# Sample rows of two input projections: four column groups of 256 columns over half of the contraction each, with a sum on VectorE

## The chip, the cores and the metric

The kernel runs on one NeuronCore of a Trainium2 chip. The metric is device time in microseconds (us), the median of several runs. TensorE (PE) multiplies matrices and writes to PSUM; ScalarE (ACT), VectorE (DVE) and GpSimd (POOL) work on elements; SyncE (SP) issues the DMAs here. In the profile PEld is the loading of TensorE's stationary operand, which can overlap matmuls.

## What is computed

One inference step of a two-layer decoder on 512 prompt tokens (SEQ) and 32 sample tokens (8 sequences of 4, NS), width 1024. Layer A is dilated window attention, layer B native sparse attention. Each layer begins with one projection of the normalised input; queries and keys are then normalised per head of 64, rotated, and used as matrices with the head dimension on partitions.

```python
def project_a(h, w_in, q_gain, k_gain, pos):
    u = jnp.einsum('ntd,de->nte', h, w_in)
    qkv = u[..., :QKV_A].reshape(N, T, 3, N_GROUPS_A, HEADS_A, HEAD_DIM)
    z = u[..., QKV_A:]
    q = rope(rms_norm(qkv[:, :, 0], q_gain), pos)
    k = rope(rms_norm(qkv[:, :, 1], k_gain), pos)
    return q, k, qkv[:, :, 2], z
...
def project_b(h, w_in, q_gain, k_gain, pos):
    u = jnp.einsum('ntd,de->nte', h, w_in)
    q = rms_norm(u[..., :WIDTH_B].reshape(N, T, HEADS_B, HEAD_DIM), q_gain)
    kv = u[..., WIDTH_B:o1].reshape(N, T, N_KV_B, KV_HEADS_B, HEAD_DIM)
    gates = jax.nn.sigmoid(u[..., o1:o1 + 3 * HEADS_B].reshape(N, T, 3, HEADS_B))
    z = u[..., o1 + 3 * HEADS_B:]
```

The layer's result is x + W_out(mixer(x) * silu(z)). All numbers are 32-bit floats.

## The kernel before

The program is a row of stages; each stage has one instruction list per engine, ordered by semaphores, and ends with a barrier of all engines (`Stage.block`). The stages touched are the two projections (`project_a_stage`, `project_b_stage`) and the starts of the stages behind them that pick up the sample rows.

A projection walks over column groups of up to 512 weight columns, c = 0 to 9 in A (queries 0-2, keys 3-5, values 6-8, gate z 9) and c = 0 to 7 in B (queries 0-1, three key/value pairs 2-4, 48 gate columns 5, z 6-7). For each c it takes four prompt tiles of 128 tokens (t = 0 to 3) and the sample tile of 32 tokens (t = 4): one unit each. A prompt unit is eight matmuls of 128x512, one for each chunk k of the contraction of 1024 (L444 in A, L1299 in B). A sample unit has only 32 rows, so the 512 columns are split in four parts of 128, and each part is written to its own 32 PSUM partitions: for each k four matmuls of 32 rows by 128 columns (L440, L1296). The result is a tile of 128 partitions (part j on partitions 32j to 32j+31) by 128 columns. B's column group 5 is an exception: its sample unit is one 32x48 product.

Three PSUM banks (U) take turns; a unit's matmuls wait until the unit three before it has left its bank. For queries and keys ScalarE squares the bank (L463, L1327), VectorE sums the squares per head (`first`: L503, L1385), GpSimd forms 1/sqrt (L482, L1355), VectorE scales and rotates together with GpSimd (`second`: L511 to L522 and L1396 to L1418; POOL L492, L1367). VectorE's list is first(i), second(i-1), first(i+1) and so on. Three units later TensorE transposes the rotated tile (`turn`: L429 in A, L1270 to L1276 in B) and ScalarE copies it out (`evacuate`: L455, L1313, L1316). Values are copied, z goes through SiLU (L471, L1339, L1341); the last unit of each projection is a sample unit of z. SP loads the next weights once a column group is done and stores keys and values; a sample key unit is stored in four pieces of 128 columns.

Behind A, `sample_a_stage` turns the sample gates `T.z` (L847). Behind B, `prepare_sample_b_stage` turns `T_z` (L1973) and multiplies the compression weights with a position table (L1982).

Of the kernel before, what the change touches and what calls it, by code (L numbers as in the profile page):

```python
# [335 lines left out]
def project_a_stage(S, hT, W, QK, V, Z):  # L336
# [5 lines left out]
    for c in range(10):  # L342
        for t in range(TILES + 1):
# [3 lines left out]
            u.R, u.H = P, (HA // 4 if u.s else HA)  # L347
# [3 lines left out]
            if u.qk:  # L351
                n_qk += 1
            else:
                n_lin += 1
            units.append(u)
    qk_units = [u for u in units if u.qk]
    with ExitStack() as ctx:
# [10 lines left out]
        swapped = sb("swapped", [P, 2, WA])  # L368
        rot = sb("rotated", [P, 4, WA])
        s_w = [S.lasting_sem(f"pa_w{i}") for i in range(2)]  # L370
        s_gains, s_tabs = S.sem("pa_gains"), S.sem("pa_tabs")
        s_u, s_lin, s_sq, s_ss, s_ms, s_rstd = (S.sem("pa_" + n) for n in ("u", "lin", "sq", "ss", "ms", "rstd"))
        s_n, s_st, s_sw, s_rot, s_tr, s_ev = (S.sem("pa_" + n) for n in ("n", "st", "sw", "rot", "tr", "ev"))
# [3 lines left out]
        for u in qk_units:  # L377
            if u.c >= 3:
                stored = u.t == TILES or u.g or u.t == TILES - 1
                if stored:  # L380
                    n_kout[u.i % 4] += 64 if u.s else 16
                    kout_at[u.i] = n_kout[u.i % 4]
# [12 lines left out]
        with S.block() as block:  # L395
            @block.sync
            def _(sp):
                for i, name in enumerate(("a_q_norm", "a_k_norm")):
                    sp.dma_start(gains[:, i, :], A[name].broadcast_to((P, DH))).then_inc(s_gains, 16)
                for c in range(10):  # L400
# [4 lines left out]
                    for u in units[5 * c:5 * c + 5]:  # L405
                        if u.i in kout_at and u.qk:
                            sp.wait_ge(s_rot, u.i + 1)
                            if u.s:
                                for j in range(4):
                                    sp.dma_start(dest(u, 0)[:, :, j * P:(j + 1) * P],  # L410
                                                 rot[j * NS:(j + 1) * NS, u.i % 4, 0:P]).then_inc(s_kout[u.i % 4], 16)
                            else:
                                sp.dma_start(dest(u, 0), rot[:, u.i % 4, :]).then_inc(s_kout[u.i % 4], 16)
                        if 6 <= c < 9 and (u.s or u.g or u.t == TILES - 1):
                            sp.wait_ge(s_lin, u.i + 1)
# [5 lines left out]
            def _(pe):  # L421
                ident = S.const("ident")

                def turn(u):
# [3 lines left out]
                    for j in range(u.W // P):  # L428
                        ins = nc.tensor.transpose(T[u.i % 2][:, j * P:(j + 1) * P], rot[:, u.i % 4, j * P:(j + 1) * P], ident)  # L429
                    ins.then_inc(s_tr, 1)  # L430
                for u in units:
                    if u.t == 0:
                        pe.wait_ge(s_w[u.c % 2], 16 * (u.c // 2 + 1))
                    if u.v >= 3:
                        old = units[u.v - 3]
                        pe.wait_ge(s_n if old.qk else s_lin, old.i + 1)
                    for k in range(KC):
                        if u.s:
                            for j in range(4):
                                ins = nc.tensor.matmul(U[u.v % 3][j * NS:(j + 1) * NS, 0:P], hT[:, k, SEQ:TOK],  # L440
                                                       W[:, u.c % 2, k, j * P:(j + 1) * P], start=(k == 0), stop=(k == KC - 1),
# [9 lines left out]
            def _(act):  # L451
                def evacuate(u):
                    act.wait_ge(s_tr, u.i + 1)
                    R = rows_of(u.t)
                    nc.scalar.activation(QK[:, u.c, :, u.t * P:u.t * P + R],  # L455
                                         T[u.i % 2][:, 0:4 * R].rearrange("p (j r) -> p j r", j=4), ACT.Copy).then_inc(s_ev, 1)
                for u in units:
                    act.wait_ge(s_u, u.v + 1)
                    src = U[u.v % 3][:, 0:u.W]
                    if u.qk:  # L460
                        if u.i:
                            act.wait_ge(s_ss, u.i)
                        nc.scalar.activation(sq[:, 0:u.W], src, ACT.Square).then_inc(s_sq, 1)  # L463
                    elif u.c < 9 and u.s:
                        for j in range(4):
# [2039 lines left out]
```

## Time and profile before

| | |
|---|---|
| median of 3 runs | 1407.66 us (1402.65 to 1413.33) |
| profiled execution | 1407.01 us, its span 1405.2 us |
| busy in the span | PE 1224.7 (87%), PEld 795.3, DVE 466.8 (33%), ACT 388.6, POOL 304.0 |
| mean granted TensorE clock | 0.939 |
| DMA | 197.21 MB, 140 GB/s |

The span runs from the first to the last instruction. A line such as L440 is a line of the kernel. A program matmul in 32 bits appears as two records of the trace. Matmuls are pipelined, so their records overlap; starts say more than the sum of durations.

### The profile page before, as it was taken

The page shows a single profiled execution, that of the slowest core. Times are in us where ns is not written, and L with a number is a line of the kernel's source. Part 1 is how long each engine was busy: PE and PEld are TensorE (multiplying, and loading weights), DVE is VectorE, ACT ScalarE, POOL GpSimd, SP SyncE. Part 2 cuts the span into 40 slices and gives each one's busy share as a digit, 9 for nine tenths or more (in the row PEclk, how much of TensorE's full clock was granted, in tenths as well). Part 3 has the DMA queues.
Part 4 walks back from the last instruction along what each step waited for, and adds up shares of the span by engine and source line. Part 5 has one row for each costly group of instructions (what it writes and reads, how often), then busy time and mean ns, then how long its engine had stood idle before and what let it go on. Part 6 is the DMA issues. An engine that isn't in the chain of part 4 may idle for free. (4 is left out here: it accounts for less than half of the span.)

```text
span 1405.2 us, 20952 instructions
## 1 busy us (share of the span) xinstructions
PE 1224.7 (87%) x7869; PEld 795.3 (57%) x7869; DVE 466.8 (33%) x1201; ACT 388.6 (28%) x941; POOL 304.0 (22%) x432
## 2 busy tenths in 40 slices
PE   3999999998996896999999979999469797976498
PEld 2576575676775733454464555555257585855343
DVE  1333332001556312342220126666223434342310
ACT  4111111111663304121120126666223333232100
POOL 1455554000002001374320015545200000000000
PEclk9999999999999997899989979999779998998799
DMA  6143344341207993023343427765693145432801
GB/s 223 37 173 151 129 151 152 129 181 53 82 5 199 322 304 120 2 93 121 131 150 109 72 74 223 240 227 193 218 303 88 52 145 156 137 104 84 216 20 45
DMA packets 71134, 197.21 MB, mean 140 GB/s; under 512 B 8618, under 2 KB 13530, under 8 KB 68858
## 3 DMA queue, kind: packets, MB, share of 16 engines
q1 hardware_dynamic: 71034, 195.87, 43.2%
q8 instruction: 63, 1.03, 0.3%
q14 instruction: 37, 0.30, 0.1%
HBM read 185.16 MB, written 73.28 MB: 184 GB/s over the span
## 5 line engine op out<-in xcount | busy, mean ns | idle before, releaser
L444 PE MATMUL bank<-la_region,la_hT 128*128 128x512 f32 x640 | 283.2, 599 | 1.7 <-PEq L164 1.7
L444 PEld LDWEIGHTS bank<-la_region,la_hT 128*128 128x128 f32 x640 | 173.1, 275 | 96.2 <-issue 46.7
L1299 PE MATMUL bank<-lb_region,lb_oT 128*128 128x512 f32 (+2 forms) x528 | 211.2, 560 | 2.0 <-PEq L164 1.6
L1299 PEld LDWEIGHTS bank<-lb_region,lb_oT 128*128 128x128 f32 (+1 forms) x528 | 96.1, 198 | 105.8 <-issue 104.7
L1491 PE MATMUL bank<-cs_chunks_turned,lb_region 128*128 128x252 f32 x512 | 126.5, 393 | 4.7 <-ACT cs_hidden L1555 3.9
L1491 PEld LDWEIGHTS bank<-cs_chunks_turned,lb_region 128*128 128x128 f32 x512 | 96.7, 199 | 18.9 <-issue 5.7
L1544 DVE COPY cs_chunks_turned<-bank 64x512 f32<-64x512 f32 x64 | 43.7, 683 | 121.9 <-PE bank L1476 121.8
L1546 ACT ACTIVATE cs_chunks_turned<-bank 64x512 f32<-64x512 f32 x64 | 37.9, 593 | 139.1 <-PE bank L1476 139.0
L492 POOL TENSOR_TENSOR pa_swapped<-pa_normed,pa_tables 128x256 f32<-128x256 f32 (+1 forms) x60 | 50.2, 855 | 77.3 <-DVE pa_normed L511 77.3
L1872 POOL TENSOR_SCALAR ab_probs<-ab_probs,ab_rec,lb_gates 128x128 f32<-128x128 f32 (+3 forms) x96 | 58.1, 619 | 33.9 <-DVE ab_rec L1918 33.7
L1587 POOL TENSOR_SCALAR cs_ms<-cs_ss 63x4 f32<-63x4 f32 x8 | 1.5, 187 | 278.7 <-DVE cs_ss L1598 278.7
L463 ACT ACTIVATE pa_squares<-bank 128x512 f32<-128x512 f32 (+1 forms) x30 | 16.0, 533 | 162.4 <-PE bank L444 154.8
L2148 PE MATMUL bank<-consts,sb_sel_pages 128*128 128x128 f32 x128 | 26.5, 362 | 35.8 <-DMA sb_sel_pages<-in_cache_nsa_paged 19.3
L1118 PE MATMUL bank<-lb_region,lb_oT 128*128 128x512 f32 x128 | 55.2, 593 | 0.0
L1767 PE MATMUL bank<-lb_kT,lb_qp 64*128 64x512 f32 (+3 forms) x256 | 53.2, 494 | 1.8 <-PEq L164 1.1
L1842 ACT ACTIVATE ab_probs<-ab_probs,ab_low 128x128 f32<-128x128 f32 (+3 forms) x96 | 52.5, 550 | 0.0
L1476 PE MATMUL bank<-consts,lb_region 128*128 128x128 f32 x144 | 26.4, 308 | 29.5 <-DMA lb_region<-in_cache_nsa_paged 24.1
L482 POOL TENSOR_TENSOR pa_rstd<-pa_mean_square,consts 128x8 f32<-128x8 f32 (+1 forms) x30 | 51.0, 1699 | 2.5
L1904 DVE CUSTOM_DVE_ANT_0 ab_probs<-bank,consts 128x128 f32<-128x128 f32 (+3 forms) x96 | 42.9, 486 | 16.6 <-PE bank L1767 16.6
L1327 ACT ACTIVATE pb_squares<-bank 128x256 f32<-128x256 f32 (+3 forms) x25 | 10.7, 430 | 131.7 <-PE bank L1299 126.4
L2148 PEld LDWEIGHTS bank<-consts,sb_sel_pages 128*128 128x128 f32 x128 | 20.1, 188 | 43.5 <-DMA sb_sel_pages<-in_cache_nsa_paged 19.8
L685 POOL TENSOR_TENSOR la_z<-la_z,aa_rec 128x512 f32<-128x512 f32 x4 | 4.2, 1043 | 187.4 <-DVE aa_rec L700 187.4
(334 smaller groups left out, 1814.1 us busy)
## 6 DMA issues: line engine op xcount, KB each, us to landing
la_region<-in_a_w_in SPq DMA_DIRECT2D x10, 2048.0 KB, 8.0
sb_sel_pages<-in_cache_nsa_paged SPq DMA_DIRECT2D x64, 256.0 KB, 4.6
out_new_dil_s<-in_cache_dil SPq DMA_DIRECT2D x8, 2032.0 KB, 12.6
lb_region<-in_b_w_in SPq DMA_DIRECT2D x7, 2048.0 KB, 7.8
la_region<-in_cache_dil SPq DMA_DIRECT2D x13, 1024.0 KB, 16.4
lb_region<-in_cache_nsa_paged SPq DMA_DIRECT2D x32, 256.0 KB, 6.5
sb_cmp_pages<-in_cache_nsa_paged SPq DMA_DIRECT2D x32, 256.0 KB, 3.8
sb_win_rows<-in_cache_nsa_win SPq DMA_DIRECT2D x8, 1024.0 KB, 8.3
```

The costliest lines, as they stand in the source:

```text
L444: ins = nc.tensor.matmul(U[u.v % 3][:, :], permuted(hT[:, k, :], u.g, u.t), W[:, u.c % 2, k, :], start=(k == 0), stop=(k == KC - 1))
L482: nc.gpsimd.tensor_tensor(rstd[:, i % 2, 0:H], ms[:, 0:H], S.const("half_power")[:, 0:H], ALU.pow).then_inc(s_rstd, 1)
L492: nc.gpsimd.tensor_tensor(o3[:, :, lo:lo + HALF], n3[:, :, HALF - lo:DH - lo], tab, ALU.mult).then_inc(s_sw, 1)
L1118: ins = nc.tensor.matmul(S.banks[v % 4][:, :], oT[:, k, t * P:(t + 1) * P], W[:, k, half * 512:half * 512 + 512], start=(k == 0), stop=(k ...
L1299: ins = nc.tensor.matmul(U[u.v % 3][0:u.R, 0:n], hT[:, k, u.t * P:u.t * P + u.R], W[:, u.c % 2, k, 0:n], start=(k == 0), stop=(k == KC - 1))
L1491: ins = nc.tensor.matmul(self.hid_bank[:, 0:KVH * nb], self.w1[:, kv, off, mm, :], self.chunksT[:, y % 2, :, mm, off:off + nb], start=(rm ...
L1544: nc.vector.tensor_copy(dst, src).then_inc(self.s_ev[0], 1)
L1767: nc.tensor.matmul(SC[u][:, 0:b.N], QP[part, 1, 4 * b.j + g, own_q], KT[part, 1 if b.win else 0, b.j, 0:b.N], start=True, stop=True).then_ ...
L1842: nc.scalar.activation(slots[i][:, 0:b.N], slots[i][:, 0:b.N], ACT.Exp, bias=low[:, i:i + 1], scale=-1.0, accum_out=den[:, i:i + 1]).then_ ...
L1872: nc.gpsimd.tensor_scalar(slots[i][:, 0:b.N], slots[i][:, 0:b.N], rec[:, i:i + 1], GATES[:, b.t, at:at + 1], ALU.mult, ALU.mult).then_inc( ...
L1904: nc.vector.tensor_tensor_reduce(slots[i][:, 0:b.N], SC[u][:, 0:b.N], S.const("causal")[:, (TILES - 1 - b.t) * P:], -SCALE, 3e38, ALU.add, ...
L2148: ins = nc.tensor.transpose(B[4 + x % 2][:, c * P:(c + 1) * P], src[:, j * P:(j + 1) * P], ident)
```

## The change

Each part of a sample unit is now 256 columns wide, so there are two parts; the four column groups hold the two parts for even k and the two parts for odd k. So a unit has 16 matmuls of 32 rows by 256 columns, and partitions 64 to 127 of the bank hold the other half of the contraction. ScalarE copies that half to SBUF (`part`), VectorE adds the two halves (`summed`) into `raw` or directly into the value rows, and the rest of the chain reads `raw`: a tile of 64 partitions by 256 columns (in B's key/value groups, 32 partitions of keys and 32 of values). The bank is free after the sum. The rotated sample tile is turned by two transposes of 64 rows instead of one of 128 (B's keys: two of 32 rows instead of one of 64), and copies, stores and the pick-up in later stages follow the new layout; a sample key unit is stored in two pieces.

```diff
@@ project_a_stage (project_b_stage alike)
-            u.R, u.H = P, (HA // 4 if u.s else HA)
+            u.R, u.H = (2 * NS, HA // 2) if u.s else (P, HA)
...
                     for j in range(u.W // P):
-                        ins = nc.tensor.transpose(T[u.i % 2][:, j * P:(j + 1) * P], rot[:, u.i % 4, j * P:(j + 1) * P], ident)
+                        ins = nc.tensor.transpose(T[u.i % 2][:, j * u.R:(j + 1) * u.R], rot[0:u.R, u.i % 4, j * P:(j + 1) * P],
+                                                  ident[0:u.R, 0:u.R])
...
-                        pe.wait_ge(s_n if old.qk else s_lin, old.i + 1)
+                        if old.s:
+                            pe.wait_ge(s_raw, old.c + 1)
+                        else:
+                            pe.wait_ge(s_n if old.qk else s_lin, old.i + 1)
...
                         if u.s:
-                            for j in range(4):
-                                ins = nc.tensor.matmul(U[u.v % 3][j * NS:(j + 1) * NS, 0:P], hT[:, k, SEQ:TOK],
-                                                       W[:, u.c % 2, k, j * P:(j + 1) * P], start=(k == 0), stop=(k == KC - 1),
+                            for j in range(2):
+                                at = (2 * (k % 2) + j) * NS
+                                ins = nc.tensor.matmul(U[u.v % 3][at:at + NS, 0:u.W], hT[:, k, SEQ:TOK],
+                                                       W[:, u.c % 2, k, j * u.W:(j + 1) * u.W], start=(k < 2), stop=(k >= KC - 2),
                                                        skip_group_check=True)
...
+                    if u.s:
+                        if u.c:
+                            act.wait_ge(s_raw, u.c)
+                        nc.scalar.activation(part[:, :], src[2 * NS:P, :], ACT.Copy).then_inc(s_part, 1)
+                        if not 6 <= u.c < 9:
+                            act.wait_ge(s_raw, u.c + 1)
+                            src = raw[:, :]
...
+                def summed(u):
+
+                    dve.wait_ge(s_part, u.c + 1)
+                    src = U[u.v % 3]
...
+                        ins = nc.vector.tensor_tensor(raw[:, :], src[0:u.R, 0:u.W], part[:, :], ALU.add)
+                    ins.then_inc(s_raw, 1)
+
                 def first(u):
                     i = u.i
+                    if u.s:
+                        summed(u)
@@ project_b_stage, summed: keys and values
+                    if u.kv:
+                        dve.wait_ge(s_n, u.i - TILES)
+                        nc.vector.tensor_tensor(raw[0:NS, :], src[0:NS, 0:256], part[0:NS, :], ALU.add)
+                        ins = nc.vector.tensor_tensor(T_rows[NS:2 * NS, u.c - 2, :], src[NS:2 * NS, 0:256], part[NS:2 * NS, :], ALU.add)
@@ prepare_sample_b_stage
             for j in range(2):
-                ins = nc.tensor.transpose(S.banks[0][:, j * P:(j + 1) * P], T_z[:, j, :], S.const("ident"))
+                for g in range(2):
+                    at = (2 * j + g) * 2 * NS
+                    ins = nc.tensor.transpose(S.banks[0][:, at:at + 2 * NS], T_z[:, j, g * P:(g + 1) * P], S.const("ident")[0:2 * NS, 0:2 * NS])
```

How the instructions stand on TensorE at the start of layer A's projection, before: `bank<-la_region,la_hT` is a product of weights and tokens, `bank<-consts,pa_rotated` a transpose; shapes are rows by columns of the output.

```order
L444 MATMUL bank<-la_region,la_hT 128x512 x8
L429 MATMUL bank<-consts,pa_rotated 128x128
L444 MATMUL bank<-la_region,la_hT 128x512 x8
L429 MATMUL bank<-consts,pa_rotated 128x128 x4
L440 MATMUL bank<-la_region,la_hT 32x128 x32
```

The same place after the change.

```order
L455 MATMUL bank<-la_region,la_hT 128x512 x8
L435 MATMUL bank<-consts,pa_rotated 128x64 x2
L455 MATMUL bank<-la_region,la_hT 128x512 x8
L435 MATMUL bank<-consts,pa_rotated 128x128 x4
L451 MATMUL bank<-la_region,la_hT 32x256 x16
```

No row moved; the sample unit's matmuls are half as many and twice as wide, and the turn of the sample tile is two transposes of 64 rows.

On VectorE, the end of layer B's key units (c=4) before: `lb_win` is the rotated prompt tile, `lb_s_rows` the sample's, `pb_square_sum` the reduction.

```order
L1418 TENSOR_TENSOR lb_win<-pb_straight,pb_swapped 128x256
L1385 TENSOR_REDUCE pb_square_sum<-pb_squares 64x2
L1396 TENSOR_TENSOR pb_normed<-bank,pb_rstd 128x256
L1405 TENSOR_TENSOR pb_straight<-pb_normed,pb_tables 128x256
L1418 TENSOR_TENSOR lb_win<-pb_straight,pb_swapped 128x256
L1396 TENSOR_TENSOR pb_normed<-bank,pb_rstd 64x128
```

The same place after the change.

```order
L1508 TENSOR_TENSOR lb_win<-pb_straight,pb_swapped 128x256
L1460 TENSOR_TENSOR pb_summed<-bank,pb_partial 32x256
L1461 TENSOR_TENSOR lb_s_rows<-bank,pb_partial 32x256
L1473 TENSOR_REDUCE pb_square_sum<-pb_squares 32x4
L1485 TENSOR_TENSOR pb_normed<-bank,pb_rstd 128x256
L1494 TENSOR_TENSOR pb_straight<-pb_normed,pb_tables 128x256
L1508 TENSOR_TENSOR lb_win<-pb_straight,pb_swapped 128x256
L1485 TENSOR_TENSOR pb_normed<-pb_summed,pb_rstd 32x256
```

Two additions stand ahead of the sample's reduction, and so ahead of the last prompt tile's normalisation; the sample's normalisation reads the sum instead of the bank.

On ScalarE, the end of layer A's projection before, where `la_z` is the gate.

```order
L471 ACT_TABLE_LOAD
L471 ACTIVATE la_z<-bank 128x512 x4
L471 ACTIVATE la_z<-bank 128x128
L160 UNCONDITIONAL_BRANCH
L645 UNCONDITIONAL_BRANCH
```

The same place after the change; the branches lead through the barrier into the next stage.

```order
L493 ACT_TABLE_LOAD
L493 ACTIVATE la_z<-bank 128x512 x4
L478 ACTIVATE pa_partial<-bank 64x256
L487 ACTIVATE la_z<-pa_summed 64x256
L160 UNCONDITIONAL_BRANCH
L687 UNCONDITIONAL_BRANCH
```

The last SiLU now reads VectorE's sum of the bank and of the copy made just before it.

## Rows read from the trace of the kernel before

**Rows 1.** Busy time in projections A and B (us; PE, PEld, DVE, ACT, POOL, clock, DMA)

```profile
33.70:344.40 310.70, 310.29 (x1382) 201.72 (x1382) 74.50 (x128) 43.71 (x90) 107.00 (x120) 0.99 0.33 125
577.00:797.40 220.40, 219.59 (x1039) 111.95 (x1037) 47.25 (x94) 35.43 (x86) 75.64 (x109) 0.98 0.32 103
```

**Rows 2.** Waits of TensorE in projection A: total us, times, longest

```profile
PE bank L444 <- PEq L164: 1.7, 1, 1.7
```

**Rows 3.** Timeline (start, us, engine, line): four column groups at once, merged

```profile
63.37 1.96 PE L440 MATMUL bank<-la_region,la_hT 128*32 128x128 f32 x64
540.99 1.93 PE L935 MATMUL bank<-la_w_out,la_hT 128*32 128x256 f32 x32 [1.69 <-DVE la_hT L1056]
1142.12 1.95 PE L2232 MATMUL bank<-sb_sel_pages,sb_p_turned 128*32 128x128 f32 x64
```

**Rows 4.** Timeline of TensorE: a 128-row transpose, a 64-row transpose, between 512-column matmuls

```profile
86.30 1.45 PE L444 MATMUL bank<-la_region,la_hT 128*128 128x512 f32 x3
87.58 0.27 PE L429 MATMUL bank<-consts,pa_rotated 128*128 128x128 f32 x1
87.69 1.14 PE L444 MATMUL bank<-la_region,la_hT 128*128 128x512 f32 x2
...
712.55 1.45 PE L1299 MATMUL bank<-lb_region,lb_oT 128*128 128x512 f32 x3
713.93 0.27 PE L1272 MATMUL bank<-consts,lb_s_rows 64*128 64x64 f32 x1
714.14 1.12 PE L1299 MATMUL bank<-lb_region,lb_oT 128*128 128x512 f32 x2
```

**Rows 5.** Transposes of 63 rows: one pair in the timeline; all, ns min/median/max

```profile
1066.23 0.31 PE L1516 MATMUL bank<-consts,cs_keys 63*128 63x63 f32 x2 [0.93 <-ACT lb_vc_s L1568]
...
L1516 PE MATMUL bank<-consts,cs_keys x16: 222/232/271, 1066.2 to 1287.5; 63*128 63x63 f32 x16
```

**Rows 6.** Timeline at projection A's end and behind projection B's barrier

```profile
344.06 0.28 ACT L471 ACTIVATE la_z<-bank 128x128 f32<-128x128 f32 x1 [1.32 <-PE bank L440]
...
798.11 0.41 PE L1973 MATMUL bank<-consts,lb_s_z 128*128 128x128 f32 x2 [1.15 <-PEq L164]
...
799.30 11.83 PE L1982 MATMUL bank<-lb_peT,lb_region 128*128 128x1 f32 x64 [0.35 <-DVE lb_k_gain L2002]
```

**Rows 7.** Durations (ns min/median/max) of ScalarE and VectorE on 63 or 64 rows of 256

```profile
L1546 ACT ACTIVATE cp_chunks_turned<-bank x8: 378/379/381, 813.1 to 824.2; 64x256 f32<-64x256 f32 x8
L1602 DVE TENSOR_TENSOR cs_keys<-bank,cs_rstd x8: 416/417/417, 1057.9 to 1284.8; 63x256 f32<-63x256 f32 x8
L1566 ACT ACTIVATE cs_squares<-bank x8: 363/363/378, 1055.7 to 1282.6; 63x256 f32<-63x256 f32 x8
```

**Rows 8.** Timeline: VectorE behind a sample unit of B's queries

```profile
602.29 0.69 DVE L1396 TENSOR_TENSOR pb_normed<-bank,pb_rstd 128x512 f32<-128x512 f32 x1 [2.42 <-POOL pb_rstd L1355]
```

**Rows 9.** Timeline: B's last key units (c=4) and the gate units (128x48)

```profile
723.76 0.44 DVE L1418 TENSOR_TENSOR lb_win<-pb_straight,pb_swapped 128x256 f32<-128x256 f32 x1 [0.83 <-POOL pb_swapped L1367]
724.02 1.05 POOL L1355 TENSOR_TENSOR pb_rstd<-pb_mean_square,consts 128x4 f32<-128x4 f32 x1
...
725.11 0.42 DVE L1396 TENSOR_TENSOR pb_normed<-bank,pb_rstd 128x256 f32<-128x256 f32 x1 [0.71 <-POOL pb_rstd L1355]
...
725.59 1.99 PE L1299 MATMUL bank<-lb_region,lb_oT 128*128 128x48 f32 x16
725.61 1.10 POOL L1367 TENSOR_TENSOR pb_swapped<-pb_normed,pb_tables 128x128 f32<-128x128 f32 x2 [0.54 <-DVE pb_normed L1396]
...
728.18 2.17 PE L1299 MATMUL bank<-lb_region,lb_oT 128*128 128x48 f32 x16 [0.37 <-DVE pb_normed L1396]
...
730.28 0.37 PE L1272 MATMUL bank<-consts,lb_s_rows 64*128 64x64 f32 x1
```

**Rows 10.** Busy time around L1982, columns as in rows 1

```profile
798.00:801.50 3.50, 3.04 (x24) 2.67 (x24) 2.41 (x28) 1.80 (x6) 0.95 (x1) 1.00 0.47 125
801.50:811.20 9.70, 9.63 (x46) 9.54 (x45) 3.51 (x40) 0.00 (x0) 0.00 (x0) 0.50 0.38 67
```

More of the change, by code:

```diff
@@ L352, in project_a_stage @@
                 n_qk += 1
-            else:
+            elif not u.s:
                 n_lin += 1
@@ L528, in _ @@
                 second(qk_units[-1])
+                for u in units:
+                    if u.s and not u.qk:
+                        summed(u)
 def rope_tab(tabs, which, part, u):
@@ L846, in _ @@
                 ident = S.const("ident")
-                nc.tensor.transpose(B[5][:, 0:P], T.z[:, :], ident).then_inc(s_zt, 1)
+                for j in range(2):
+                    ins = nc.tensor.transpose(B[5][:, j * 2 * NS:(j + 1) * 2 * NS], T.z[:, j * P:(j + 1) * P], ident[0:2 * NS, 0:2 * NS])
+                ins.then_inc(s_zt, 1)
                 def turn(m):
@@ L1289, in _ @@
                         old = units[u.v - 3]
[L1290 to L1292 removed]
+                        if old.s and old.c != 5:
+                            pe.wait_ge(s_raw, old.n_raw + 1)
+                        else:
+                            pe.wait_ge(s_n if old.qk else s_lin, old.i + 1)
+                            if old.kv:
+                                pe.wait_ge(s_v, old.n_v)
                     for k in range(KC):
                         if u.s and u.c != 5:
[L1295 to L1297 removed]
+                            for j in range(2):
+                                at = (2 * (k % 2) + j) * NS
+                                ins = nc.tensor.matmul(U[u.v % 3][at:at + NS, 0:256], hT[:, k, SEQ:TOK], columns(u, k, j),
+                                                       start=(k < 2), stop=(k >= KC - 2), skip_group_check=True)
                         else:
@@ L1327, in _ @@
                         sq_ins = nc.scalar.activation(sq[0:u.R, 0:w_], src[0:u.R, 0:w_], ACT.Square)
[L1328 to L1330 removed]
+                        if u.kv and not u.s:
                             dst = {2: ROWS[:, u.t, 256:512], 3: ROWS[:, u.t, 768:1024], 4: WINR[:, u.t, 256:512]}[u.c]
@@ L1424, in _ @@
                 second(qk_units[-1])
+                for u in units:
+                    if u.s and u.c > 5:
+                        dve.wait_ge(s_u, u.v + 1)
+                        summed(u)
 class Compress:
```

179 lines of the change are left out of this document (114 added, 65 removed).

## Prediction

> **What bounds the kernel now.** I read the page first, then busy time by stage, then the waits of TensorE in the two projection stages, then the timeline where a sample unit stands. In layer A's projection TensorE is busy 310.29 of 310.70 us, in layer B's 219.59 of 220.40 [rows 1]. It waits there for nothing but the first weights (1.7 us) and one 0.37 us wait for VectorE's `pb_normed` [rows 2, 9]. So within these stages each microsecond of TensorE's own row counts, and what the change does to ScalarE, VectorE, GpSimd and the stores counts only where it makes TensorE wait, or behind the last matmul of a stage, where the barrier waits for the slowest engine.
>
> **(a) The sample matmuls.** There are 17 changed units: ten in A, seven in B (the gate column, c=5, stays). Each had 32 matmuls of 128 columns and has 16 of 256. In the trace each matmul is two records, so a unit is 64 records; it takes 1.96 us [rows 3]. The new form already runs in this kernel: layer A's last output product at L935 is 16 matmuls of 32 rows by 256 columns into the four column groups (32 records), and it takes 1.93 us [rows 3]. Twice as wide and half as many comes out the same. So the gain is 0.02 us a unit, 17 x 0.02 = **-0.3 us**. What differs from L935 is that two column groups now hold another chunk of the contraction than the other two. The value products at L2232 have another stationary tile in each of the four groups, and 64 records take 1.95 us there too [rows 3], so I expect no loss.
>
> **(b) Turning the sample rows.** A rotated sample tile was 128 rows by 128 columns: one transpose. It is now 64 rows by 256 columns: two transposes over 64 rows each (32 rows for B's keys). This is on TensorE's path. With one 128-row transpose in the stream, from the start of the last three 512-column matmuls ahead of it to the start of the next pair is 87.69 - 86.30 = 1.39 us, and the pair takes 1.14. With one 64-row transpose (B's sample keys, already so) it is 714.14 - 712.55 = 1.59 us, and the pair 1.12 [rows 4]. So going to 64 rows and back costs 0.20 - 0.02 = 0.18 us a turn, since the next weights no longer load behind the last matmul. The Trainium skill, "TensorEngine Tiling (Array Packing)", Key Properties, says that changing the tiling mode drains TensorE; the trace agrees, with 0.18 us for a 64-row transpose between 128-row matmuls. Were there no drain, the sum would end at 1411.9; with it, at 1413.3. A second transpose of this form adds 0.09 us: two of 63 rows span 0.31 us, one alone 0.22 at least [rows 5]. A: six units, each 0.18 + 0.09 = 0.27, sum 1.6. B's two query units had two 128-row transposes and get four of 64 rows: 0.18 + 2 x 0.09 = 0.36 each, 0.7. B's two key units had one 64-row transpose and get two of 32 rows: 0.09 each, 0.2. Sum **+2.5 us**; bounds: 12 additional transposes at 0.09 = 1.1 below (no switch), 3.5 above (12 at 0.11, the 128-row transpose's step from 87.58 to 87.69 [rows 4], and 0.27 for the switch at each of the eight turns that newly have it).
>
> **(c) Turning the sample gates.** `T_z` goes through four 64-row transposes instead of two 128-row ones, at a stage's start where TensorE leads (two take 0.41 us now [rows 6]); `T.z` through two instead of one. Nearest price: 0.09 a transpose and 0.18 for the switch, together **+0.4 us**, bounds 0 and 0.5.
>
> **(d) The end of each projection stage.** The last unit of both stages is a sample gate unit. Now ScalarE takes one 0.28 us SiLU and the barrier follows [rows 6]. After the change ScalarE copies the second halves (64x256, 0.38), VectorE adds (64x256, 0.42), ScalarE does the SiLU (0.36, the row of a 63x256 square) [rows 7]. With two handoffs of 0.04, as from the end of GpSimd's power at 725.07 to VectorE's start at 725.11 [rows 9], this is 1.24, against 0.28: about +1.0 us at each of two barriers, **+2.0 us**; bounds 1.4 and 2.4. Nothing runs beside it: TensorE is done, and the next stage's first instructions stand behind the barrier.
>
> **(e) The keys' last sample unit in B (c=4).** Elsewhere a sample unit is followed by units of some 7 us (31 us a column group less 2, over four), which cover its longer chain (copy, add, square, reduce). At c=0 VectorE is idle 2.42 us between the sample's reduction and the next normalisation [rows 8], more than an addition of 0.42 and a longer square and reduction take. Behind c=4 come the gate units, 1.9 us each, and TensorE has slack of nearly nothing: it already waits 0.37 us [rows 9]. VectorE ends the rotation of t=2 at 723.76 + 0.44 = 724.20. Now the sample's short reduction follows; after the change come two additions of 32x256 (0.42 each), ScalarE's square (0.36) and a reduction of 32x256 (0.42, the additions' length) [rows 7]. With handoffs the normalisation of t=3 starts near 725.95 instead of 725.11 and takes 0.42, so TensorE starts the second gate unit near 726.4 instead of 725.59. The third no longer waits for the sample's normalisation but only for its sum; it starts 2.05 us behind the second, that unit's 1.99 and a turn's edge [rows 9], at 728.45 against 728.18. GpSimd's chain for the sample (mean square 0.2, power 1.05, two products 1.10, after L1355's and L1367's rows [rows 9], between them VectorE's normalisation 0.42 and behind them its sum 0.44) then ends its rotation near 731.3, and TensorE turns it at about 731.35 instead of 730.28: **+1.1 us**, bounds 0 and 1.6.
>
> **(f) The clock behind B's barrier.** L1982's 64 records run at a granted clock of 1.00 (2.4 GHz) up to 801.5 and at 0.50 (1.2 GHz) after, so they take 11.83 us [rows 6, 10]. TensorE had little to do since the projection's end at 797.4. If the clock falls at the same distance from that, a start delayed by 1.2 us leaves about ten records fewer at the full clock, up to 1.1 us more; if it falls later, nothing. I take the middle, **+0.6**.
>
> The halved stores (12 for 24 of the sample keys) and the shorter copies of the value rows hide behind TensorE's row; SP's next weight load is asked for a column group ahead, about 31 us in A (310.7/10), so they are worth 0.
>
> **Sum.** -0.3 + 2.5 + 0.4 + 2.0 + 1.1 + 0.6 = +6.3 us. The profiled execution took 1407.01 us (its span 1405.2 and 1.8 around it), 0.65 below the median of 1407.66. 1407.0 + 6.3 = **1413.3 us**, 0.4% longer. All terms at their low end give +2.2 (1409), at their high end +8.8 (1416).
>
> **Rivals.**
> *Most of it is covered:* no switch in (b), nothing in (c), (e) and (f): -0.3 + 1.1 + 2.0 = +2.8, 1409.8 us. For it: no row has two 64-row turns between 512-column matmuls. Against it: the 0.18 us of the single turn [rows 4].
> *The count of instructions, not the columns, sets a sample unit:* then 32 records at the present 1.96/64 us save 0.98 us a unit, 17 x 0.98 = 16.7, and with the other terms 1407.0 - 16.7 + 6.6 = 1397 us. Against it: L935's 32 records in 1.93 us [rows 3]. The Trainium skill, "TensorEngine Tiling (Array Packing)", Instruction Overhead, puts some 60 cycles on each matmul, from which an estimate is 16 x 60 cycles at 2.4 GHz, 0.4 us a unit or 6.8 us in all, and 1406.8 us for the kernel; the trace shows no such saving at 256 columns.
> *Slower, column groups:* groups with different contraction chunks run only two at a time. The 1.7 us in which a unit streams (1.96 less the 0.27 of a last record [rows 3, 4]) doubles: 17 x 1.7 = 29, 1442 us. It decides if TensorE takes over 2.2 us for a unit. Against it: L2232's 1.95 us [rows 3].
> *Slower, handshake:* ScalarE and VectorE wait for each other at every sample unit, and the delay of (e) appears at the other ten normalised sample units too: 10 x 1.1 = 11, 1424.3 us. It decides where VectorE's slack is under 1.3 us. Against it: the 2.42 us [rows 8]; for it: GpSimd, whose chain this lengthens, is the busiest helper in B's projection, 75.64 us [rows 1].
>
> **How the numbers follow.** Forecast 0.78; mostly covered 0.10; handshake 0.05; column groups 0.04; count 0.03. A measurement of this kernel can tell about 1% from no change (its three runs lie between 1402.65 and 1413.33). 1% faster is below 1393.6: only the count rival comes near, 0.02. 1% slower is above 1421.7: the column groups, most of the handshake, 0.08. Within 1%: 0.90. For the range I take the sum's bounds, 1409 to 1416, and widen them by the spread of runs: 1406 to 1420; what is left out is the two slower rivals, the count rival and some tails, under 0.2.
>
> **What would show it right or wrong.** (a) The new line's 32 records a unit span 1.93 us, not 1.0 or 3.6. (b) A 64-row pair in the stream shows 1.6 to 1.7 us from the three matmuls' start to the next pair. (d) 1.25 us between ScalarE's first and last end at the two barriers. (e) TensorE waits for VectorE at the second and fourth gate units, about a microsecond together. (f) L1982 takes about a microsecond longer. The prediction is wrong if TensorE's rows in the projections change by more than 5 us, if new waits appear at units other than c=4, or if the time falls.

## The result and the profile after

The changed kernel takes 1418.97 us (median of 17 executions, 1410.87 to 1424.04) against 1409.31 us of the kernel before (17 executions, 1402.65 to 1413.38): ratio 1.0065, 95% interval 1.0049 to 1.0081. That is +9.2 us, between 6.9 and 11.4. The forecast was +6.3 us and 1413.3 us, with a range of 1406 to 1420. The profiled execution took 1418.19 us, 0.8 below the median, its span:

```profile
span 1416.4 us, 19929 instructions
```

Busy time by stage, columns as in [rows 1]. The first two lines are the two projections, over the same stretches of the program as there (B's begins 12.8 us behind its first matmul, in both kernels); the third begins with the first record of the line behind B's barrier (L1982 before, L2078 now) and ends with the next stage's first matmul:

```profile
32.00:344.60 312.60, 312.31 (x1068) 194.51 (x1068) 82.51 (x140) 44.70 (x87) 111.44 (x120) 0.99 0.33 124
583.36:804.16 220.80, 219.68 (x820) 107.55 (x818) 53.26 (x103) 37.86 (x89) 79.84 (x108) 0.98 0.32 103
807.16:822.23 15.07, 13.81 (x64) 13.73 (x65) 5.77 (x65) 0.28 (x2) 0.00 (x0) 0.50 0.36 72
```

TensorE is still busy nearly all of both projections. A's grew from 310.70 to 312.60 us. B's grew from 220.40 to 220.80 only: its gate column group grew by 1.3 us, and the group behind that shrank by 1.2 (the junction at c=4 below). And the line behind the barrier, 11.83 us in [rows 6], takes 13.81.

A turn between 512-column matmuls, and four sample units, in the timeline of TensorE (start, us, line):

```profile
84.69 1.45 PE L455 MATMUL bank<-la_region,la_hT 128*128 128x512 f32 x3
86.07 0.33 PE L435 MATMUL bank<-consts,pa_rotated 64*128 64x64 f32 x2
86.34 1.25 PE L455 MATMUL bank<-la_region,la_hT 128*128 128x512 f32 x2
...
93.96 1.93 PE L451 MATMUL bank<-la_region,la_hT 128*32 128x256 f32 x32
...
126.13 1.93 PE L451 MATMUL bank<-la_region,la_hT 128*32 128x256 f32 x32
...
253.44 1.93 PE L451 MATMUL bank<-la_region,la_hT 128*32 128x256 f32 x32
...
283.09 1.93 PE L451 MATMUL bank<-la_region,la_hT 128*32 128x256 f32 x32
```

The same four units in the kernel before:

```profile
95.21 1.95 PE L440 MATMUL bank<-la_region,la_hT 128*32 128x128 f32 x64
...
127.05 1.96 PE L440 MATMUL bank<-la_region,la_hT 128*32 128x128 f32 x64
...
253.03 1.95 PE L440 MATMUL bank<-la_region,la_hT 128*32 128x128 f32 x64
...
282.70 1.95 PE L440 MATMUL bank<-la_region,la_hT 128*32 128x128 f32 x64
```

A unit is 32 records in 1.93 us and not 64 in 1.95 to 1.96. The distance from one sample unit to the next is a whole column group with nothing else in it that the change touches: with a sample turn in it 31.84 us before (127.05 - 95.21) and 32.17 after; without one 29.67 before (282.70 - 253.03) and 29.65 after. TensorE waits for nothing inside these groups, and in all the traces of this study they come out the same to 0.01 us. So they price an edit far better than whole times, which spread over some 10 us.

The end of A's projection:

```profile
344.39 0.38 ACT L478 ACTIVATE pa_partial<-bank 64x256 f32<-64x256 f32 x1 [1.30 <-PE bank L451]
344.81 0.42 DVE L533 TENSOR_TENSOR pa_summed<-bank,pa_partial 64x256 f32<-64x256 f32 x1 [28.81 <-ACT pa_partial L478]
345.26 0.42 ACT L487 ACTIVATE la_z<-pa_summed 64x256 f32<-64x256 f32 x1 [0.48 <-DVE pa_summed L533]
...
346.47 0.82 PE L656 MATMUL bank<-la_qk 64*128 64x512 f32 x2 [2.15 <-PEq L164]
```

Copy, addition and SiLU span 1.29 us, where one SiLU of 0.28 stood [rows 6].

So far all is as forecast but for sizes. What the forecast did not have is layer A's sampled attention, between these two projections. TensorE's waits there, in the kernel before (engine, line, waited for: total us, times, longest):

```profile
PE bank L866 <- issue: 1.9, 2, 1.5
...
PE bank L855 <- issue: 1.3, 1, 1.3
...
PE bank L876 <- issue: 0.3, 1, 0.3
```

and in the changed kernel (L899, L910 and L920 are what L855, L866 and L876 were):

```profile
PE bank L920 <- issue: 5.2, 2, 3.1
...
PE bank L910 <- issue: 0.6, 2, 0.3
```

From the first weight load for the turned cache rows to the first matmul of the layer's last output product it is 110.53 us before and 114.56 after:

```profile
430.46:540.99 110.53, 95.48 (x1110) 57.37 (x1110) 44.89 (x95) 18.58 (x33) 8.66 (x9) 0.97 0.89 262
```

```profile
432.25:546.81 114.56, 100.09 (x1109) 60.79 (x1108) 44.78 (x95) 18.57 (x33) 8.32 (x9) 0.93 0.88 253
```

The work is the same. TensorE's busy time rises from 95.48 to 100.09 us, at a granted clock of 0.93 where it was 0.97. The waits put down to "issue", in which TensorE waits for nothing that the profile shows, go from 3.5 to 5.8 us.

### The profile page after: what moved, and what is told of

It is laid out like the page before. It is cut to its first block and busy times, and to the rows that moved or that the text cites. A ratio compares the mean times of both kernels' runs of the same rounds, so it can differ in the third digit from the quotient of the medians.

```text
span 1416.4 us, 19929 instructions
## 1 busy us (share of the span) xinstructions
PE 1235.9 (87%) x7340; PEld 789.8 (56%) x7340; DVE 482.1 (34%) x1224; ACT 392.8 (28%) x942; POOL 313.0 (22%) x432
## 5 line engine op out<-in xcount | busy, mean ns | idle before, releaser
L485 ACT ACTIVATE pa_squares<-bank 128x512 f32<-128x512 f32 x24 | 14.3, 597 | 143.5 <-PE bank L455 143.5
L541 DVE TENSOR_REDUCE pa_square_sum<-pa_squares 128x8 f32<-128x512 f32 (+1 forms) x30 | 18.9, 631 | 74.3 <-ACT pa_squares L485 74.3
```

## The experiments

**What "issue" is here.** Count TensorE's instructions in the trace: weight loads, matmul records (two of each for a product), waits and drains. The instructions before which TensorE stands in "issue" in this stage are numbers 4802, 5314, 5571 and 5826 in the kernel before and 4290, 4802, 5314 and 5571 in the changed one. They are other places of the work, but always 194 or 195 above a multiple of 256. Code has a DMA queue of its own on the page (kernel before, then after; packets, MB):

```profile
q8 instruction: 63, 1.03, 0.3%
```

```profile
q8 instruction: 59, 0.97, 0.3%
```

A packet is 16.4 KB, and four packets are gone with 1,061 of TensorE's 16,299 instructions, about 256 each. In this stage the DMA engines are 0.88 busy with the cache, and each block's packet lands 5 to 8 us after TensorE has begun on the block ahead of it. Where TensorE runs through its 256 instructions faster than that, it waits, until some 1.4 us behind the packet. In the stage ahead, with a DMA share of 0.17, the packets land at most 1.6 us after that beginning in these two traces, a block lasts over 11 us, and TensorE doesn't wait. All fourteen traces of this study hold 44 waits of this kind. All are in the sampled attention, all at such a place, and each ends 1.2 to 1.7 us behind the landing of a packet of this queue. The Trainium skill, "Runtime: NRT & Kernel Launch", Instruction fetch mechanics, has code arriving in blocks of 16 KiB, 256 instructions, and the cost of crossing a block mostly hidden. The trace agrees on the block. The crossing is not hidden in this stage of the changed kernel, where a wait of 3.06 us stands:

```profile
468.32 0.28 PE L920 MATMUL bank<-la_hT,sa_q_padded 128*32 128x32 f32 x10 [3.06 <-issue]
...
492.41 0.68 PE L920 MATMUL bank<-la_hT,sa_q_padded 128*32 128x32 f32 x54 [2.10 <-issue]
```

The change takes 628 instructions away ahead of this stage (the turn of `T.z` is number 4536 before, 3908 after), and 628 is twice 256 and 116. So every block ends 116 instructions elsewhere in the work.

**Halves of the change, and the blocks moved alone.** `a_only` is the change in `project_a_stage` and the two `T.z` places, `b_only` the rest of the diff. `after_pages` and `before_pages` add waits that are long fulfilled to TensorE's stream in A's projection, until the blocks end where the other kernel has them: 116 instructions in the one, 140 in the other. The lines are of `after_pages`, whose 207 waits make 116 instructions, since some share one:

```diff
+                spare = list(range(207))
...
                     if u.v >= 3:
+                        for _ in range(5):
+                            if spare:
+                                spare.pop()
+                                pe.wait_ge(s_w[u.c % 2], 16 * (u.c // 2 + 1))
```

> Layer A's part of the change alone; layer B is as before. By the terms of the prediction that belong to A (sample products -0.2, turns +1.6, turning T.z +0.2, the late end +1.0) it is 2.6 us slower than before. The first comparison of the two traces shows some 5 us more in the sampled attention of layer A, which the prediction did not have. Theory 'code blocks': TensorE's instructions come in blocks of 256, the blocks come late in that stage since the DMA engines are full, and the change takes 628 instructions away ahead of it, so that the blocks end at other places. Then this kernel, whose instructions up to there are the changed kernel's, loses the 5 us too: +7.5 us, ratio 1.0053. Rival 'chance': the clock fell by chance in the one profiled execution; then +2.6 us, ratio 1.0018.

> Layer B's part of the change alone; layer A is as before. By the prediction's terms that belong to B (sample products -0.1, turns +0.9, turning T_z +0.2, the late end +1.0, the junction at c=4 +1.1, the clock behind the barrier +0.6) it is 3.7 us slower than before. Theory 'code blocks': the sampled attention of layer A is as before (blocks end where they did), so nothing is added there: +3.7 us, ratio 1.0026. Rival 'chance': the same number, +3.7. What else is to be read: how far the turn of the last sample keys is late (about 1 us), whether that is given back in the gate columns behind it, and what the stage behind B's barrier takes (13.4 us in the changed kernel against 11.5 before).

> The changed kernel with 116 instructions more on TensorE, all of them waits that are long fulfilled, spread over layer A's projection; they put the ends of the blocks of 256 in the sampled attention of layer A back to where they were before the change. Theory 'code blocks': the waits for code of 3.06 and 2.10 us there and the two stretches at half the clock behind them go, 4 to 5 us less than the changed kernel, about +5 us against before, ratio 1.0035; the added waits cost under 0.5 us. Rival 'chance': as the changed kernel, ratio 1.0065, or above it by what the waits cost.

> The kernel before with 140 instructions more on TensorE, waits that are long fulfilled, spread over layer A's projection; they put the ends of the blocks of 256 in the sampled attention of layer A to where the changed kernel has them. Nothing else is changed. Theory 'code blocks': that stage becomes 4 to 5 us longer, with waits for code of 2 to 3 us and stretches at half the clock behind them: +4.5 us, ratio 1.0032. Rival 'chance': no difference from before, ratio 1.000.

Measured: `a_only` 1414.45 us, ratio 1.0039 (1.0022 to 1.0056); `b_only` 1409.80, 1.0014 (0.9991 to 1.0037); `after_pages` 1415.97, 1.0052 (1.0034 to 1.0071); `before_pages` 1410.51, 1.0014 (0.9997 to 1.0031). `a_only`'s +5.4 us (of the medians) lies halfway between the two theories' 2.6 and 7.5, `b_only`'s +0.8 below both; the two block kernels lie on the side that "code blocks" says, but in the ratios by 2 us each where 4 to 5 were expected, and their intervals hold their originals too. The added waits cost nothing where they stand: the column groups of A are 31.84 us in `before_pages` and 32.17 in `after_pages`, as without them. Times alone don't settle it; the waits have to tell. TensorE's waits in the sampled attention of `before_pages`, whose work is that of the kernel before:

```profile
PE bank L881 <- issue: 3.3, 2, 2.8
PE bank L871 <- issue: 1.8, 1, 1.8
PE bank L860 <- issue: 0.5, 1, 0.5
```

They are like the changed kernel's: the long one is at L881, which is L876 of the kernel before, and the sum is 5.6 us. In `after_pages`:

```profile
PE bank L915 <- issue: 2.2, 1, 2.2
PE bank L904 <- issue: 1.0, 1, 1.0
```

L915 and L904 are the lines at which the kernel before waits (L866 and L855); the sum is 3.2. So where the blocks end sets where TensorE waits for code, and how long. What it does to the stage follows below with the other traces.

**The same programs again.**

> The kernel before, unchanged, for a second trace. Layer A's sampled attention (from the first turn of cached rows to the first matmul of its last output product) took 110.5 us in the first trace, and the part from the end of layer B's prefill attention to its output product 347.2 us. Theory 'chance': the same program takes 110 to 116 and 344 to 353 us there from execution to execution, as the stretches at half the clock fall; so one or both differ here by over 1 us from the first trace. Theory 'code blocks': 110.5 again to some 0.5 us, since the blocks end at the same places. In both the column groups of layer A's projection lie 31.84 us apart again.

> The changed kernel, unchanged, for a second trace. In the first, layer A's sampled attention took 114.6 us and the part behind layer B's prefill attention 349.1. Theory 'chance': one or both differ here by over 1 us. Theory 'code blocks': 114.6 again, at least 3 us above the kernel before. In both the column groups of layer A's projection lie 32.17 us apart, and the two late ends are 2.12 and 2.20 us, as in the first trace.

Measured: 1407.39 and 1415.61 us (one execution each). The sampled attention repeats, 110.34 and 114.49 us:

```profile
428.35:538.69 110.34, 95.90 (x1109) 57.28 (x1109) 44.90 (x95) 18.62 (x33) 8.67 (x9) 0.97 0.93 263
```

```profile
431.85:546.34 114.49, 98.55 (x1110) 59.31 (x1108) 44.90 (x95) 18.59 (x33) 8.47 (x9) 0.94 0.88 253
```

The part from the end of B's prefill attention to its output product does not: 349.8 for 347.2 in the kernel before, 347.0 for 349.1 in the changed one. Both theories hold, in different stages. Over all fourteen traces of the study:

```
sampled attention of A        waits for code, us                 the stage, us
blocks end as before (5)      1.5 2.8 3.2 3.5 3.5   mean 2.9     110.3 110.3 110.5 112.5 115.2   mean 111.8
blocks end as after (9)       4.0 to 6.4            mean 5.4     111.9 to 114.6                  mean 113.6
```

The waits for code do not overlap, +2.5 us. The stage's time does: the 115.2 is `b_only`, where TensorE waited 3.4 us for cache data, which no other trace shows at that length; the 112.5 is `after_pages`, with a granted clock of 0.91. The means differ by 1.8 us. The granted clock of the stage was 0.97 in the other three of the five, and 0.92 to 0.94 in all nine. That the blocks move the waits is shown. That the stage's mean goes up by about 2 us is what the traces say, with two of five against a clean split. In both traces of the changed kernel the clock fell to 0.50 for 3.4 us within 1.1 us of the end of each of the two long waits (at 469.2 and 493.1 in the first). In `a_only`, with three waits of 1.8 to 2.1 us, it fell behind none. So the waits may have brought the lower clock in the changed kernel; that they do so in general is not shown.

**The turns over 128 rows.**

```diff
-    T[u.i % 2][:, j * u.R:(j + 1) * u.R], rot[0:u.R, u.i % 4, j * P:(j + 1) * P], ident[0:u.R, 0:u.R]
+    T[u.i % 2][:, j * P:(j + 1) * P], rot[:, u.i % 4, j * P:(j + 1) * P], ident
```

and the same for `plain` and `rot` of B's queries; ScalarE's copies of the turned tiles follow.

> The changed kernel, but the sample tiles of layer A's queries and keys and of layer B's queries are turned over all 128 rows (as many transposes, each over 128 rows, the lower half stale rows that nobody reads), so TensorE stays at 128-row tiles. In the runs so far a column group of A with a sample turn lies 32.17 to 32.18 us behind the one before it, against 31.84 before the change, and 33.57 against 33.22 in B's. Theory 'switch': 0.18 us of these 0.34 are the change of TensorE between 64-row and 128-row tiles, the rest is the additional transpose: about 31.98 us in A and 33.3 in B, 1.5 us less in all than the changed kernel. Rival 'count': the additional transposes cost all of it, and the groups stay at 32.17 and 33.57. Rival 'all switch': 31.84 to 31.87, 2.5 us less.

Measured: 1415.93 us, ratio 1.0048 (1.0029 to 1.0068). Two sample units of A:

```profile
95.09 1.93 PE L450 MATMUL bank<-la_region,la_hT 128*32 128x256 f32 x32
...
127.02 1.93 PE L450 MATMUL bank<-la_region,la_hT 128*32 128x256 f32 x32
```

31.93 us, where the change made 32.17 of 31.84. So of a turn's cost in A, 0.355 us (0.335 and the 0.02 that the unit gives back), 0.24 are the switch to 64 rows and back and 0.11 the additional transpose. In B's query groups, 33.22 and 31.42 before, 33.57 and 31.76 after, it is 33.42 and 31.62: 0.15 for the switch, 0.11 for each of two transposes. In A theory "switch" holds (31.98 expected). In B the group lies between it (33.3) and "count" (33.57): there the two transposes cost more than the switch.

**The sample gates not last.**

```diff
-        for t in range(TILES + 1):
+        for t in (0, 1, 2, TILES, 3) if c == 9 else range(TILES + 1):     # c == NC - 1 in B
```

> The changed kernel, but in the last column group of both projections the sample unit comes fourth and the fourth full unit last. Theory 'late end': the 2.50 us from the last sample matmul to the next stage's first matmul in A (2.58 in B, against 1.39 before) are ScalarE's copy, VectorE's addition and ScalarE's SiLU in a row; behind a full unit there is one SiLU of 128x512 of 0.6 us, so 1.7 us from the last matmul in both, 1.6 us less in all than the changed kernel. Rival: the barrier waits for another engine; then both stay at 2.5 us.

Measured: 1413.60 us, ratio 1.0038 (1.0016 to 1.0060). The next stage's first matmul in A:

```profile
347.05 1.25 PE L656 MATMUL bank<-la_qk 64*128 64x512 f32 x4 [1.45 <-PEq L164]
```

TensorE stands 1.45 us at A's end and 1.5 at B's, where it stood 2.15 and 2.23 (1.15 before the change): the late end is the chain of copy, addition and SiLU. But only 0.4 and 0.6 us of the 0.7 each are kept, from the last group's first matmul to the next stage's. By this difference a sample unit in the middle of the group, with 512-column matmuls behind it, costs about 0.2 to 0.3 more than as the last.

**The junction at c=4.**

```diff
-                        nc.vector.tensor_tensor(raw[0:NS, :], src[0:NS, 0:256], part[0:NS, :], ALU.add)
-                        ins = nc.vector.tensor_tensor(T_rows[NS:2 * NS, u.c - 2, :], src[NS:2 * NS, 0:256], part[NS:2 * NS, :], ALU.add)
+                        nc.vector.tensor_tensor(raw[0:NS, :], src[0:NS, 0:256], part[0:NS, :], ALU.add).then_inc(s_key, 1)
+                        return
...
+                    if late:
+                        k = late.pop()
+                        nc.vector.tensor_tensor(T_rows[NS:2 * NS, k.c - 2, :], U[k.v % 3][NS:2 * NS, 0:256], part[NS:2 * NS, :],
+                                                ALU.add).then_inc(s_raw, 1)
```

ScalarE's square waits for `s_key`; the new lines stand behind the normalisation of the unit ahead.

> The changed kernel, but VectorE adds the value half of B's sample keys one step later, behind the normalisation of the unit ahead, so that ScalarE's square waits for one addition and not for two. In the runs so far the gate column group (from its first matmul to the next group's first) takes 13.0 to 13.9 us in kernels with B's change and 11.9 to 12.1 in those without. Theory 'VectorE's chain': 0.42 us less here, 12.6 to 12.9 us at the same clock, and TensorE's wait of 0.7 us for the second gate unit goes down to about 0.3. Rival 'GpSimd': its longer power and products (1.05 and 1.10 us against 0.74 and 0.70) set the turn of the last sample keys, and the column group stays at 13.0 to 13.4.

Measured: 1414.99 us, ratio 1.0051 (1.0031 to 1.0071). The gate units, first in the changed kernel and then here:

```profile
733.05 1.99 PE L1359 MATMUL bank<-lb_region,lb_oT 128*128 128x48 f32 x16 [0.69 <-DVE pb_normed L1485]
...
735.11 3.17 PE L1359 MATMUL bank<-lb_region,lb_oT 128*128 128x48 f32 x16
...
738.21 0.42 PE L1327 MATMUL bank<-consts,lb_s_rows 32*128 32x32 f32 x2
```

```profile
734.20 1.99 PE L1359 MATMUL bank<-lb_region,lb_oT 128*128 128x48 f32 x16
736.26 1.88 PE L1359 MATMUL bank<-lb_region,lb_oT 128*128 128x48 f32 x16
738.96 0.31 PE L1327 MATMUL bank<-consts,lb_s_rows 32*128 32x32 f32 x2 [0.82 <-DVE lb_s_rows L1519]
```

The wait of 0.69 for the second gate unit is gone, and the last turn comes 4.76 us behind that unit and not 5.16: the VectorE chain held TensorE there. The group took 10.36 us, 2.5 to 3.5 less than in the other traces with B's change, and that is more than the chain. The third gate unit ran in 1.88 us and not 3.17: the granted clock fell to 0.50 at 735.4 us there and at 741.4 here, and rose again after 10.2 us there and after 3.4 here. In `mended`, which has the same edit, the group took 11.33. Counted from B's first matmul the clock fell at 170.0 and 167.0 us in these two traces, at 163.6 to 166.5 in the others. Whether the shorter wait brings that, or chance, two traces don't settle.

The same holds for the change itself. In every trace the clock falls to 0.50 within the gate column group and rises again in the group behind it. Both groups together, in `before`, `before_again` and the changed kernel (columns as in [rows 1]):

```profile
723.58:767.34 43.76, 43.39 (x215) 25.44 (x213) 2.78 (x8) 7.66 (x17) 4.05 (x9) 0.88 0.47 169
```

```profile
721.50:763.59 42.09, 41.71 (x215) 24.81 (x213) 2.78 (x8) 7.68 (x17) 4.07 (x9) 0.92 0.49 176
```

```profile
730.24:774.13 43.89, 43.20 (x185) 25.53 (x183) 4.12 (x10) 7.92 (x17) 4.78 (x9) 0.88 0.46 169
```

Where the stretch at 0.50 lasted 10.2 us, the two groups took 43.8 us in two traces without B's change and 43.9 to 44.0 in six with it (`late_v`, `mended` and `before_mend` have edits at this place and are not counted). It lasted 6.8 us in the other two without (42.1) and 13.7 in one with (45.6). So at equal clock the change costs 0.1 to 0.2 us here. Whether it also lengthens the stretch is not shown.

**TensorE kept busy at B's barrier.**

```diff
+                for _ in range(12):
+                    nc.tensor.matmul(S.banks[7][:, 0:P], ident, ident, start=True, stop=True)
```

> The changed kernel, with 12 products of the unit matrix with itself (128x128, into a bank that nobody reads) behind TensorE's last unit of B's projection, so that it is busy while the last sample gates are finished and the barrier is passed. Their result is not used. Theory 'idle': the 64 records of the line behind the barrier take longer after the change because TensorE stood idle 1.2 us longer ahead of them and the clock falls at a set distance from that; from the first of them to the next stage it is 14.1 to 15.1 us in kernels with B's change, 13.1 to 14.6 in those without; with the products 13.1 or less. Rival 'light work': the 64 records of one column each bring the clock down themselves, and it stays at 14 to 15 us, or the fall has no fixed place.

Measured: 1417.50 us, ratio 1.0059 (1.0040 to 1.0078).

```profile
809.89 11.72 PE L2080 MATMUL bank<-lb_peT,lb_region 128*128 128x1 f32 x64 [0.35 <-DVE lb_k_gain L2102]
```

11.72 us and not 13.81; up to the next stage 12.97 and not 15.07. But the products delay the barrier by 1.46 us, so 0.6 is left against this trace of the changed kernel, and 0.3 against the mean of step (f) below. With 4 or 5 products (the two kernels below) the 12.97 were 14.56 and 14.28 us, no less than without any. And without any product the stretch took 13.08 and 13.12 us in the traces of `before` and `a_only`. So these runs don't show that idle time brings the clock down, nor that the products keep it up.

**All edits together, and what carries over to the kernel before.**

> The changed kernel with four edits together: the turns over 128 rows, the sample gates fourth and not last, the value halves added later, and 5 products of the unit matrix with itself behind B's last unit (their result is not used). Theory: the terms are apart from each other, so that they add: A's column groups 31.93 us, B's 33.42 and 31.62, the gate column group 10.4 to 12.8, the ends 1.4 each; against the changed kernel -1.5, -0.9, -0.4 to -2.6, and 0 to -1.8 for the line behind the barrier: 2 to 4 us above the kernel before, ratio 1.0015 to 1.003. Rival: what one edit gives is taken back by the clock elsewhere; then as the changed kernel, 1.0065. The gate column group at 10.4 again would show that the later addition brought it; at 12.5 or more, that the clock did in the single run.

> The kernel before with the two edits that carry over to it: the sample keys of layer B turned over all 128 rows and not 64 (two turns), and 4 products of the unit matrix with itself behind the last unit of B's projection (their result is not used). Theory: 0.25 us less in each of two column groups (29.8 for 30.04, 30.5 for 30.78), and the line behind the barrier at 13.1 us or less and not up to 14.6: together 0.5 to 1.5 us, ratio 0.999 to 0.9996, which this measurement cannot tell from none. Rival: the products delay the barrier by more than they give.

Measured: `mended` 1414.09 us, ratio 1.0039 (1.0021 to 1.0056), +5.5 us, between 3.0 and 7.9: about 4 us less than the change alone, as the terms say (groups 31.93, 33.42 and 31.62, TensorE's stands at the ends 1.4 and, partly filled by the products, 0.8). It is still above the kernel before, where 2 to 4 us were expected. `before_mend` 1408.42, 0.9997 (0.9979 to 1.0015): no difference. Of its two edits the wide turn of the first sample keys gave 0.29 us in the group that holds it (30.49 for 30.78; 30.04, in which no such turn stands, stayed). The other turn lies in the gate column group, which took 11.05 us in this one trace and 11.9 to 12.1 in the four others of B as it was. The products cost 0.73 at the barrier. No version beats the kernel before by an amount that can be measured.

## Why the prediction was right, and where it was not

The forecast (within 1%, slower) held, and 1418.97 lies in the range; the likeliest time was 5.7 us too low. Of these, 2.3 us are the base: the sum was added to the profiled execution's 1407.0, and the median of 17 is 1409.3. The rest is the change. Its +9.2 us lie above the sum's own high end of +8.8, so the time is in the range only because that had been widened by the spread of runs. By its own steps, with the traces of this study:

- **(a)** -0.02 us a unit: exact (29.67 to 29.65 us in each group without a turn). The columns that stream set the unit, not the 32 or 64 instructions; the count rival and the column-group rival both fall with the 1.93 us.
- **(b)** The mechanism was right, the size small: 2.9 us for 2.5. The term that was mis-sized is A's turn, taken as 0.27 (0.18 for the switch, 0.09 for the transpose); it is 0.355 (0.24 and 0.11), six times 2.1 us for 1.6. The sign that the prediction named came: 1.65 us from the three matmuls' start to the next pair (84.69 to 86.34). What it had wrong is that pair, which takes 1.25 us and not the 1.12 of [rows 4]. B's queries are 0.73 for 0.7, B's keys 0.04 a turn for 0.2 in both. The Trainium skill, "TensorEngine Tiling (Array Packing)", Key Properties, says that a change of the tiling mode drains the engine. The traces agree that the change costs time: by `wide_turns` 0.24 us a turn in A and 0.15 in B.
- **(c)** `T.z` 0.2 to 0.3 us up to the weight load behind it, `T_z` 0.02, for 0.4 together.
- **(d)** 1.00 and 1.08 us (1.15 to 2.15 and to 2.23) for 1.0 each: right, and `z_earlier` shows the chain as its cause.
- **(e)** The gate column group took 11.9 to 12.1 us in four traces of B as it was before (without the wide turn) and 12.9 to 13.9 in seven of its change (without the later addition): means 11.97 and 13.19, +1.2 for 1.1. The wait at the second gate unit is there (0.69 us), the one expected at the fourth is not: the turn is late by the work ahead of it. That the size fits is luck, as the junction at c=4 shows: at equal length of the stretch at 0.50 the longer chain costs 0.1 to 0.2 us over the two groups, and the rest of the +1.2 is the clock.
- **(f)** From L1982's first record to the next stage 13.1 to 14.6 us in the same four traces (mean 13.82), 14.1 to 15.1 in seven with B's change and no products (mean 14.71): +0.9 for 0.6. The step's upper bound of 1.1 was too low for a single pair: the two profiled executions differ by 2.0 us there, since the clock had fallen when the changed kernel's records began.

Together -0.3 + 2.9 + 0.3 + 2.1 + 1.2 + 0.9 = 7.1 us. In this sum (e) and (f) stand with what the clock did in these traces. The step that is missing is in the first paragraph of the prediction: it looked for time in the two projections and at the barriers alone, and priced the removed instructions by what they do in their own units. That they shift the code blocks in a later stage, where the DMA engines are full, was in no term. It is the 2.5 us of longer waits for code and the 1.8 us of the stage's mean. With 1.8 the sum is 8.9, against a measured 9.2 (6.9 to 11.4). "New waits at units other than c=4" was named as what would make the prediction wrong, and such waits appeared, though outside the projections. The handshake rival fell: behind the first matmul of each projection TensorE's one wait listed there is that at c=4. That most is covered fell with the switch of `wide_turns`.

The two profiled spans, 11.2 us apart, are not to be matched to these means: in this pair the sampled attention differs by 4.0 us, the part behind B's prefill attention by 1.9 (in the second pair by -2.8), and the changed kernel began its first projection 1.7 us earlier.

## What to carry to other kernels

Halving the number of matmuls at twice the columns gives nothing where the columns set the time; count then what the new layout adds at the seams: switches between tile sizes, a longer chain behind the last unit of a stage, and units that follow too soon to cover it. Look beyond the edited stage: removing instructions shifts where code blocks end, and a stage with full DMA queues can pay for it. Where whole times spread by 10 us, price each edit by the distance between equal instructions in the trace, which here repeated to 0.01 us where TensorE never waited and the clock stood at one level.

## What the runs showed that I had not expected

TensorE waits for its own code: 2.9 us on average with the blocks at one place and 5.4 with them 116 instructions further, in one stage of 110 us with a DMA share of 0.88. And the granted clock makes the same program differ from execution to execution by 2 to 3 us in one stretch: behind B's prefill attention the kernel before took 347.2 us at a clock of 0.86 and 349.8 at 0.85, with 246.67 and 249.97 us of TensorE's work. The column groups in which TensorE is always busy at the full clock repeat to the hundredth.
